# Reordering VectorE's work around the turned u chunks of a hybrid attention and MLP block

### Which function is being tuned?

```python
xn = rmsnorm(x, attn_norm); proj = xn @ w_in
y_mla = mla_branch(proj, ...) @ w_mla_branch
y_fox = fox_branch(proj, f_bias) @ w_fox_branch
g_mla, g_fox = split(sigmoid(proj[..., OFF_G:]))
h = x + (g_mla * y_mla + g_fox * y_fox) @ w_out
hn = rmsnorm(h, mlp_norm)
u = square(relu(hn @ w_up))
h = h + u @ w_down
return rmsnorm(h, final_norm)
```

### What was edited?

In the table of steps: the first chunk's transpose (`hidden turns`) is due at the unit of the totals, one earlier; u's first split (`u turned`) is due one unit earlier; the row sums come one step behind that split, under a name of their own, and their own split one step behind them. GpSimd waits for the row sums before it loads over the buffer that they read. For the last group of w_out, the return of h and its split are due two units earlier.

```diff
@@ make_due
-                due[gr.last + 3 + 3 * c].append(("hidden turns", piece))
-                due[gr.last + 10 + 4 * c].append(("u turned", piece))
+                due[gr.last + 2 + 4 * c].append(("hidden turns", piece))
+                due[gr.last + 9 + 5 * c].append(("u turned", piece))
                 if piece.g in IN_CHUNK:
-                    due[gr.last + 11 + 4 * c].append(("u summed", piece))
+                    due[gr.last + 10 + 5 * c].append(("u summed", piece))
+                    due[gr.last + 11 + 5 * c].append(("u sums split", piece))
...
         if gr.name in ("y_mla", "w_out"):
+            sooner = 2 * (gr.name == "w_out" and gr.g == CHUNKS - 1)
             if gr.name == "w_out":
-                after(gr.last + TURN_UNITS["w"] - 1, "h back", gr)
-            after(gr.last + TURN_UNITS[gr.name[0]], {"y": "m turned", "w": "h turned"}[gr.name[0]], gr)
+                after(gr.last + TURN_UNITS["w"] - 1 - sooner, "h back", gr)
+            after(gr.last + TURN_UNITS[gr.name[0]] - sooner, {"y": "m turned", "w": "h turned"}[gr.name[0]], gr)
@@ gpsimd
                 pool.wait_ge(turned_split, n - 1)
+                name, g = TURNED[TURN_NO[key] - 2]
+                if name[:2] == "up" and g in IN_CHUNK:
+                    pool.wait_ge(sums_done, sums_before(name) + IN_CHUNK[g] + 1)
                 take_turn(key, turned[:, n % 2])
@@ scalar
-                    elif what == "u summed":
+                    elif what == "u sums split":
                         row_sums_to_hi(g.name, g.g)
@@ vector
                     elif what in ("m turned", "h turned", "u turned"):
-                        if what == "u turned" and g.g in IN_CHUNK:
-                            row_sums(g)
                         turned_to_lo(g)
...
                     elif what == "u summed":
+                        row_sums(g)
+                    elif what == "u sums split":
                         row_sums_to_lo(g.name, g.g)
```

### What does the profiler show before the change?

The page is one execution under the profiler, slowest core; times in us unless marked ns, Lnnn a source line. Parts: engine busy times, 40 slices in busy tenths (PEclk is TensorE's granted clock), DMA queues, the critical chain, the costliest instruction groups (busy, mean ns, idle before and its releaser), DMA issues.

```text
span 1272.8 us, 14846 instructions
## 1 busy us (share of the span) xinstructions
PE 1248.4 (98%) x5546; PEld 1030.6 (81%) x5546; DVE 993.0 (78%) x1103; ACT 685.4 (54%) x833; POOL 155.2 (12%) x253
## 2 busy tenths in 40 slices
PE   9999999999999999999998999999999999999897
PEld 7888888888888888888786888878888778888686
DVE  6676566546766677678899987999898998979964
ACT  6654345544556444455665545655455655456653
POOL 0022101103221111110101000110001100010100
PEclk9999999999999999999999999999999999999999
DMA  8798857755886688677768776877677687777871
GB/s 328 253 303 268 261 168 217 232 189 192 276 275 206 198 301 279 224 255 263 249 203 273 219 231 209 270 239 221 219 247 239 211 253 227 224 220 254 254 250 66
DMA packets 86952, 301.25 MB, mean 237 GB/s; under 512 B 11544, under 2 KB 12640, under 8 KB 86240
## 3 DMA queue, kind: packets, MB, share of 16 engines
q1 hardware_dynamic: 67536, 243.04, 57.6%
q0 software_dynamic: 18336, 55.34, 15.9%
q10 hardware_dynamic: 1008, 1.92, 0.4%
HBM read 269.45 MB, written 23.47 MB: 230 GB/s over the span
## 4 chain that ended last, share of the span: by engine, by line
PE 75%; DVE 19%; ACT 2%; issue 2%; DMA 1%; DVEq 0%; ACTq 0%; POOLq 0%
PE bank L748 46%; PE bank L794 9%; PE bank L796 9%; PE bank L795 9%; DVE hl L1332 8%; DVE wsum_lo L1355 2%; DVE wsum L1342 2%; ACT hl L1056 1%; DVE u_hl L1577 1%; DVE wsum L1345 1%; DVE blocks L1557 1%; ACT hid L1131 1%; DVE raw L1346 1%; PE bank L938 1%; PE bank L920 0%
## 5 line engine op out<-in xcount | busy, mean ns | idle before, releaser
L1332 DVE TENSOR_TENSOR hl<-raw,hl 128x1024 fp32r<-128x1024 f32 x327 | 396.8, 1232 | 180.9 <-ACT hl L1056 180.7
L1056 ACT ACTIVATE hl<-raw 128x1024 fp32r<-128x1024 f32 x327 | 340.8, 1055 | 275.9 <-PE bank L748 200.7
L748 PE MATMUL bank<-hl,x_hl 128*128 128x512 f32 (+1 forms) x1536 | 344.8, 385 | 0.3 <-ACT hl L1047 0.3
L748 PEld LDWEIGHTS bank<-hl,x_hl 128*128 128x128 f32 x1536 | 284.1, 188 | 57.0 <-ACT hl L1047 0.7
L1332 DVE TENSOR_TENSOR hl<-raw_more,hl 128x1024 fp32r<-128x1024 f32 x124 | 148.2, 1220 | 27.8 <-ACT hl L1056 27.2
L794 PE MATMUL bank<-hl,hn_hl 128*128 128x512 f32 x417 | 162.4, 390 | 1.1 <-DVE hl L1332 1.1
L796 PE MATMUL bank<-hl,hn_hl 128*128 128x512 f32 x417 | 162.2, 389 | 0.0
L795 PE MATMUL bank<-hl,hn_hl 128*128 128x512 f32 x417 | 162.2, 389 | 0.0
L794 PE MATMUL bank<-hl,u_hl 128*128 128x512 f32 x343 | 135.4, 395 | 11.8 <-DVE u_hl L1577 8.9
L1056 ACT ACTIVATE hl<-raw_more 128x1024 fp32r<-128x1024 f32 x124 | 126.3, 1048 | 35.6 <-PE bank L796 27.0
L796 PE MATMUL bank<-hl,u_hl 128*128 128x512 f32 x343 | 134.2, 391 | 0.0
(11 more groups left out here) (221 smaller groups left out, 1412.1 us busy)
## 6 DMA issues: line engine op xcount, KB each, us to landing
raw<-weights SPq DMA_DIRECT2D x330, 512.0 KB, 4.5
raw_more<-weights SPq DMA_DIRECT2D x124, 512.0 KB, 4.9
turn_rows<-blocks POOLq DMA_DIRECT2D x34, 512.0 KB, 4.0
turned<-turn_rows POOLq DMA_DIRECT2D x96, 128.0 KB, 5.9
resid<-hid POOLq DMA_DIRECT2D x14, 512.0 KB, 6.4
prob_rows<-prob_blocks POOLq DMA_DIRECT2D x8, 384.0 KB, 2.8
prob_t<-prob_rows POOLq DMA_DIRECT2D x32, 96.0 KB, 5.4
turned_h<-turn_rows POOLq DMA_DIRECT2D x20, 128.0 KB, 4.5
```

Source lines behind the costliest of these rows:

```text
L748: return nc.tensor.matmul(bank[:, gr.pair + tb, 0:gr.cols], tile[:, k, x_part, tb * P:tb * P + P], w, start=k == 0 and not x_part and not ...
L1056: nc.scalar.activation(hl[:, slot, 0], raw_unit(u), ACT.Copy).then_inc(unit_hi, 1)
L1332: nc.vector.tensor_tensor(hl[:, slot, 1], raw_unit(u), hl[:, slot, 0].bitcast(F32), ALU.subtract).then_inc(unit_split, 1)
```

### What were the times without the change?

| | before |
|---|---|
| median of three runs | 1277.6 us (1275.62 to 1278.27) |
| the profiled execution's own time | 1274.64 us |
| its span | 1272.8 us |
| TensorE (PE) busy | 1248.4 us, 98% |
| VectorE (DVE) busy | 993.0 us, 78% |
| ScalarE (ACT) busy | 685.4 us, 54% |
| granted TensorE clock | 0.997 of full speed |

### What was expected?

VectorE was taken to pace TensorE at the start of each down group following an up group; four parts at 2.6 us lose 10.4 us, perhaps 0.5 comes back, giving 1287.5 us, range 1279 to 1291.

### What happened to the run time?

The kernel now needs 0.67% more time.

The changed kernel takes 1285.11 us (1283.67 to 1287.18) beside 1276.61 us for the kernel before in the same runs: the ratio is 1.0067, with a 95% interval of 1.0047 to 1.0086. It is slower by 8.5 us. The span of the profiled execution grew from 1272.8 to 1281.8 us.

What follows compares the result with a forecast made beforehand.

Steps and rivals of the forecast that it cites:

- TensorE is paced by VectorE at the start of each first down group: Where a down group follows an up group, TensorE waits 8.9 us for u's low parts; VectorE works almost without gaps.
- The transpose waits for the square, about 1.3 us: Behind the totals, VectorE idles 1.3 us until ScalarE's square ends; the weight sums start about 2.6 us later.
- A second gap follows, since ScalarE's conversions are pushed back: ScalarE's conversion moves from 839.19 to about 841.8; VectorE waits, its subtraction starts near 842.9, and later work is 2.6 us late.
- U's low parts come 0.4 us later although 2.2 us of work went out of their way: In VectorE's list, u's low parts lose about 2.2 us of work ahead but end 0.4 us later than 856.1.
- The row sums' low parts then end the wait: TensorE needs them two units after u's low parts; with unchanged work ahead, they end 2.6 us after 862.3.
- The strongest way to the other side: TensorE's slack covers the late sums and the 8.9 us of waits go, giving 1268.7 us; chance of faster 0.13.
- Four times 2.6 us, and about 0.5 us given back: Four parts lose 4 x 2.6 = 10.4 us; h's earlier last chunk and smaller waits return perhaps 0.5 us.
- Four places: TensorE waits for u's low parts in four places, at most 2.2 us each; four parts each lose 2.6 us.

### Why was the prediction right, and where its sum was off?

The prediction was slower, 1287.5 us in a range of 1279 to 1291. The kernel takes 1285.11 us, and the main cause is the one that was named: VectorE stands idle behind the totals, because the transpose that was moved there waits for ScalarE's square. This gap of 1.36 us and 1.14 us more behind it make VectorE about 2.5 us late in each of the four parts of the MLP, and TensorE, which waits for VectorE there, with it. "Stretch" below is the time from the totals to TensorE's first product of the third seven-product pair (units 10 and 11) of the down group that follows.

- **TensorE is paced by VectorE at the start of each first down group.** Right. A stretch took 32.1 us before and 34.6 us after where the clock stayed up, and the four together grew by 8.94 us; the span grew by 9.0 us.
- **The transpose waits for the square, about 1.3 us.** Right: VectorE waited 1.36 us. The weight sums behind it had run without a gap in the kernel before, so only their place in VectorE's list held them. The Trainium skill says in Perfetto Trace Analysis, section Tensor Engine Instruction (MATMUL, LD_WEIGHTS), that VectorE and ScalarE take their work strictly first in, first out. This trace agrees, by that gap of 1.36 us.
- **A second gap follows, since ScalarE's conversions are pushed back.** Right: 1.91 us in place of 0.77 us. Together the two are 1.36 + 1.14 = 2.50 us, and the row sums' low parts came 2.58 us later. With one square left out on ScalarE, the first gap went away and the stretches shrank by 4.18 us in the four parts, for 4 x 1.06 expected. With the early transpose as the only change the kernel took 1284.07 us for 1275.32, with the same stretches (138.43 us for 138.45 in the sum): this one step is sufficient for the whole loss.
- **U's low parts come 0.4 us later although 2.2 us of work went out of their way.** Right: 0.38 us.
- **The row sums' low parts then end the wait.** Right as to which result ends it: the 8.9 us of waits for u went, and 10.8 us for the row sums came. What the prediction did not say is where TensorE loses the time. Those 10.8 us are hardly more than the 8.9 + 1.5 us of waits for u and the row sums before; the new time is a wait of 2.0 us in each part for the low parts of the weight sums, at the first seven-product pair (8.8 us in all, for 1.3). The strongest way to the other side, that the 8.9 us simply go (1268.7 us), failed at this: taking work from ahead of one operand puts it ahead of the next one that the same engine owes.
- **Four times 2.6 us, and about 0.5 us given back.** This sum was mis-sized. The stretches gave 8.94 us and not 10.4: two grew by 2.57 and 2.58 us, one by 2.19 us, and one by 1.60 us, since it held a fall of the clock in the kernel before and took 32.98 us there. The earlier start of the MLP gave back 1.61 us and not 0.5; the earlier last chunk of h alone brought the first totals forward by 1.1 us. Against that, the changed kernel's clock fell once, and the way from its first to its second stretch took 1.5 us more. That these two nearly cancel is luck. The kernel before also took 1276.61 us in these runs, 1.0 us less than the 1277.6 us from which the prediction started.
- **Four places.** The edit also moves a transpose in the second up group of each part, to which the prediction gave no cost and no reason. It cost nothing there: the ways from one stretch to the next in which the clock stayed up took 139.5 us, as before.

One thing that the prediction took for granted fell. It put no cost on the rest of the change; with the transposes put back and the rest kept, the kernel still took 1282.68 for 1275.32 us, a loss of 7.4 us. The order of u's low parts and the row sums is not to blame, as alone it took 1274.57 us for 1276.02. What remains is that u's split came one unit earlier and the row sums one step later: u's transfer was then not back, ScalarE waited 1.84 us for it and VectorE 1.17 us for ScalarE in an up group, and the clock fell in three parts out of four. How the 7.4 us divide between late transfers, the later row sums and the clock was not separated; the part in which the clock stayed up was 1.0 us longer than before. In the whole change that cost is not seen, as the ways between the stretches stay at 139.5 us where the clock stays up. That the earlier transpose brings the transfer back in time for the earlier split fits this, but was not tested by itself. So undoing the early transpose does not win the time back, though it makes the loss on its own: the two costs do not add.

### What carries over to other kernels?

When a step is moved up in an engine's list, look first at when its input is ready: if that is later than the new place, the engine stands idle there, and all that it owes behind that place is late by the gap. Where an engine is the pace, count its idle time up to the last of its results that the consumer waits for, and not up to the first, since reordering only moves the wait. A split that depends on a transfer gains nothing by standing ahead of the transfer's landing, so the two belong to one change, and each is to be timed alone as well. And the longest wait of the consumer is not always where a change costs: compare the waits before and after, place by place.

### What did the runs show of the hardware?

TensorE's granted clock fell from its upper level (2.4 GHz) to its lower one (1.2 GHz) at some of these waits. The line shows the changed kernel's first part; the granted clock was 0.50 there from 692 to 694 us:

```profile
691.45 0.76 PE L799 MATMUL bank<-wsum_hi,u_sums_hl 128*128 128x512 f32 x1 [2.67 <-DVE u_sums_hl L1381]
```

The matmuls behind it took 0.63 us each, for 0.39 us elsewhere. The same wait, of 2.67 to 2.75 us, had this after it in one part out of four in the changed kernel, and in three of four with the transposes put back and with one square left out. Shorter waits had it too: in the kernel before it came once, 1.3 us after the end of a wait of 2.24 us, and once behind such a wait with the earlier last chunk of h alone. With the early transpose alone no fall was seen behind waits of 2.2 and 0.5 us. What made it come in one part and not in another was not found. Where the rest stayed the same, a fall cost 0.9 us (a stretch of 32.98 for 32.07 us in the kernel before) and 1.5 us (a way of 141.00 for 139.48 us in the changed kernel). With one square left out, two more falls than in the changed kernel go with a gain in time that is smaller than the 4.18 us of the stretches.
